# Last down step of a decoder layer: row sums inside VectorE's additions, sums of squares on ScalarE, matmuls over all eight PSUM banks

### What does this kernel compute?

```python
h = _layernorm(ALPHA * x + mix, ln1_g, ln1_b)
ff = (jax.nn.silu(h @ w_gate) * (h @ w_up)) @ w_down
out = _layernorm(ALPHA * h + ff, ln2_g, ln2_b)

def _layernorm(x, g, b):
    mu = mean(x); var = mean(square(x - mu))
    return (x - mu) * rsqrt(var + LN_EPS) * g + b
```

### What does the change do?

Matmul units of the last step go over all eight banks. Each addition is one `scalar_tensor_tensor` with a row sum as a second output. ScalarE squares each quarter of the residual and gives the sum of squares. Five small VectorE operations make minus the mean and minus the variance from them. ScalarE's program takes the first square of tile p+1 ahead of Ln of tile p. The last two stores share one semaphore.

```diff
 def dn_bank(m):
+    if m >= DN_LAST:
+        return (4 + m - DN_LAST) % 8
     return 4 + m % 2 if m < DN_WIDE else 4 + (m - DN_WIDE) % 4
+def dn_before(m):
+    if DN_LAST + 4 <= m < DN_LAST + 8:
+        return None
+    return max([x for x in range(m) if dn_bank(x) == dn_bank(m)], default=None)
...
-                    if m >= 4:
-                        e.wait_ge(f_ad.sem, f_ad.at[m - 2 if m < DN_WIDE + 2 else m - 4])
-                    elif m >= 2:
-                        e.wait_ge(f_ad.sem, f_ad.at[m - 2])
+                    if dn_before(m) is not None:
+                        e.wait_ge(f_ad.sem, f_ad.at[dn_before(m)])
...
-            for p, t in enumerate(LAST_ORDER[:8]):
...
+            def ln2_squares(p, i):
+                t = LAST_ORDER[p]
                 q, R = p % 4, OWN_TILES[t][1]
+                x = [x for x in range(34) if dn_tile(x, True)[1] == t][i]
+                e.wait_ge(f_ad.sem, f_ad.at[DN_LAST + x])
+                for col in columns(dn_tile(x, True)[0], t):
+                    n = 4 * p + col
+                    if n >= 2:
+                        e.wait_ge(y_sq.sem, y_sq.at[n - 2])
+                    e.activation(out=sgt[n % 2][:R], in_=resid[t][:R, 512 * col:512 * (col + 1)], func=AF.Square,
+                                       bias=0.0, scale=1.0, accum_out=mom[q][:R, 1, col:col + 1]).then_inc(y_sq.sem)
+
+            for p, t in enumerate(LAST_ORDER):
+                q, R = p % 4, OWN_TILES[t][1]
+                for i in range(1 if 1 <= p < 8 else 0, 2 if p == 0 else 4):
+                    ln2_squares(p, i)
+                if p < 7:
+                    ln2_squares(p + 1, 0)
+                ln2_rstd(p)
+                if p < 8:
+                    e.wait_ge(y_rs.sem, y_rs.at[p])
+                    act(sm_[q][:R, 1:2], mv_[q][:R, 0:1], AF.Copy, scale=sm_[q][:R, 0:1]).then_inc(y_nb.sem)
+                    e.wait_ge(y_nb.sem, y_nb.at[p])
+                    act(resid[t][:R], resid[t][:R], AF.Identity, scale=sm_[q][:R, 0:1], bias=sm_[q][:R, 1:2]).then_inc(y_xn.sem)
...
+            def add_last(m, n, t, q):
                 R = OWN_TILES[t][1]
+                e.wait_ge(f_dn.sem, f_dn.at[m])
+                for i, col in enumerate(columns(n, t)):
+                    rs = resid[t][:R, 512 * col:512 * (col + 1)]
+                    ins = e.scalar_tensor_tensor(out=rs, in0=ps[64 * i:64 * i + R, dn_bank(m), :], scalar=1.0, in1=rs,
+                                                 op0=ALU.mult, op1=ALU.add, accum_out=mom[q][:R, 0, col:col + 1])
+                ins.then_inc(f_ad.sem)
+
+            def ln2_moments(p, m):
+                q, R = p % 4, OWN_TILES[LAST_ORDER[p]][1]
                 e.wait_ge(f_ad.sem, f_ad.at[m])
+                e.wait_ge(y_sq.sem, y_sq.at[4 * p + 3])
+                e.tensor_reduce(out=msum[q][:R], in_=mom[q][:R], axis=mybir.AxisListType.X, op=ALU.add).then_inc(y_bn.sem)
+                e.wait_ge(y_bn.sem, y_bn.at[p])
+                scalar(msum[q][:R], msum[q][:R], -1.0 / D, ALU.mult).then_inc(y_ag.sem)
+                e.wait_ge(y_ag.sem, y_ag.at[p])
+                scalar(mv_[q][:R, 0:1], msum[q][:R, 0:1], 0.0, ALU.add)
+                scalar(msum[q][:R, 0:1], msum[q][:R, 0:1], msum[q][:R, 0:1], ALU.mult, msum[q][:R, 1:2], ALU.add).then_inc(y_vr.sem)
+                e.wait_ge(y_vr.sem, y_vr.at[p])
+                scalar(mv_[q][:R, 1:2], msum[q][:R, 0:1], 0.0, ALU.min).then_inc(y_mv.sem)
...
-                    add_down(*units[0], t)
-                    for i in range(1, len(units)):
-                        add_down(*units[i], t)
-                        ln2_stats(*units[i - 1], t, q)
+                    for i in range(len(units)):
+                        add_last(*units[i], t, q)
                         if i == 2:
                             ln2_gain(p - 1)
-                    ln2_stats(*units[-1], t, q).then_inc(y_bn.sem)
-                    e.wait_ge(y_bn.sem, y_bn.at[p])
-                    e.bn_aggr(out=mv_[q][:R, :], in_=stt_[q][:R].rearrange("p a b -> p (a b)")).then_inc(y_ag.sem)
-                    e.wait_ge(y_ag.sem, y_ag.at[p])
-                    if p < 8:
-                        scalar(sm_[q][:R, 3:4], mv_[q][:R, 0:1], -1.0, ALU.mult).then_inc(y_mv.sem)
+                    ln2_moments(p, units[-1][0])
```

More of the change, by code:

```diff
@@ L152 @@
 DN_WIDE = 102
+DN_LAST = 34 * (NFG - 2)
 LN1_READY = {0: 3, 4: 6, 6: 8}
@@ L389, in build_nc @@
         sgt = [misc[:, 4096:4608], misc[:, 4608:5120]]
+        mom = [stt_[i][:, 0:2, 0:4] for i in range(4)]
+        msum = [stt_[i][:, 2, 0:2] for i in range(4)]
         scT = misc[:, 4608:4864].rearrange("p (j s) -> p j s", j=8)
@@ L484, in build_nc @@
         n_xn = ln_xn.part(0, 9); n_T = sig("n_T", range(9)); n_ea = sig("n_ea", range(9))
-        n_bf = sig("n_bf", range(9)); n_gs = sig("n_gs", range(19)); n_bs = sig("n_bs", range(17)); y_bl = sig("y_bl", range(2)); n_ag = ln_ag.part(NLN, 9); y_ag = ln_ag.part(NLN + 9, 9); n_g = n_gs.part(0, 9); n_b = n_bs.part(0, 9)
+        n_bf = sig("n_bf", range(9)); n_gs = sig("n_gs", range(19)); n_bs = sig("n_bs", range(17)); y_bl = sig("y_bl", range(2)); n_ag = ln_ag.part(NLN, 9); y_ag = ln_ag.part(NLN + 9, 9); y_vr = sig("y_vr", range(9)); n_g = n_gs.part(0, 9); n_b = n_bs.part(0, 9)
         gu = range(12 * NFG); dn = range(N_DN)
@@ L488, in build_nc @@
         f_dn = sig("f_dn", dn); f_ad = sig("f_ad", dn)
-        ld_s3 = [sem("ld_s3%d" % i) for i in range(4)]; st_s3 = [sem("st_s3%d" % i) for i in range(4)]; st_y2 = [sem("st_y2%d" % i) for i in range(2)]
+        ld_s3 = [sem("ld_s3%d" % i) for i in range(4)]; st_s3 = [sem("st_s3%d" % i) for i in range(4)];
         u_km = sig("u_km", range(16)); u_kv = sig("u_kv", range(16)); u_de = sig("u_de", range(16)); u_S = sig("u_S", range(16))
         y_bn = ln_bn.part(NLN + 9, 9); y_mv = ln_mv.part(NLN, 9); y_lg = ln_lg.part(NLN + 9, 9); y_rs = ln_rs.part(NLN + 9, 9)
-        y_nb = ln_nb.part(NLN, 9); y_xn = ln_xn.part(9, 10); y_g = n_gs.part(9, 10); y_b = n_bs.part(9, 8)
+        y_nb = ln_nb.part(NLN, 9); y_xn = ln_xn.part(9, 10); y_g = n_gs.part(9, 10); y_sq = sig("y_sq", range(36)); y_b = n_bs.part(9, 8)
         st_y = sem("st_y")
@@ L1164, in scalar_program, with ln2_rstd @@
                     act(cout, ps[:32, 6:8, :].rearrange("p b c -> p (b c)"), AF.Copy).then_inc(f_c2)
-            for p, t in enumerate(LAST_ORDER[:8]):
+            def ln2_squares(p, i):
+                t = LAST_ORDER[p]
                 q, R = p % 4, OWN_TILES[t][1]
[L1167 to L1172, removed]
+                x = [x for x in range(34) if dn_tile(x, True)[1] == t][i]
[6 more added lines that the diff above has]
+                                       bias=0.0, scale=1.0, accum_out=mom[q][:R, 1, col:col + 1]).then_inc(y_sq.sem)
+            def ln2_rstd(p):
+                q, R = p % 4, OWN_TILES[LAST_ORDER[p]][1]
+                e.wait_ge(y_mv.sem, y_mv.at[p])
+                act(sm_[q][:R, 2:3], mv_[q][:R, 1:2], AF.Ln, scale=-1.0, bias=LN_EPS).then_inc(y_lg.sem)
+                e.wait_ge(y_lg.sem, y_lg.at[p])
+                act(sm_[q][:R, 0:1], sm_[q][:R, 2:3], AF.Exp, scale=-0.5).then_inc(y_rs.sem)
+            for p, t in enumerate(LAST_ORDER):
[10 more added lines that the diff above has]
+                    act(resid[t][:R], resid[t][:R], AF.Identity, scale=sm_[q][:R, 0:1], bias=sm_[q][:R, 1:2]).then_inc(y_xn.sem)
         def vector_program(e):
@@ L1581, in add_down @@
                 ins.then_inc(f_ad.sem)
-            def ln2_stats(m, n, t, q):
+            def add_last(m, n, t, q):
                 R = OWN_TILES[t][1]
-                e.wait_ge(f_ad.sem, f_ad.at[m])
-                for col in columns(n, t):
-                    ins = e.bn_stats(out=stt_[q][:R, col, :], in_=resid[t][:R, col * 512:(col + 1) * 512])
-                return ins
+                e.wait_ge(f_dn.sem, f_dn.at[m])
[5 more added lines that the diff above has]
+            def ln2_moments(p, m):
+                q, R = p % 4, OWN_TILES[LAST_ORDER[p]][1]
+                e.wait_ge(f_ad.sem, f_ad.at[m])
+                e.wait_ge(y_sq.sem, y_sq.at[4 * p + 3])
[7 more added lines that the diff above has]
+                scalar(mv_[q][:R, 1:2], msum[q][:R, 0:1], 0.0, ALU.min).then_inc(y_mv.sem)
             def ln2_gain(p):
@@ L1609, in down_last @@
                     units = [(first + x, dn_tile(x, True)[0]) for x in range(34) if dn_tile(x, True)[1] == t]
-                    add_down(*units[0], t)
-                    for i in range(1, len(units)):
-                        add_down(*units[i], t)
-                        ln2_stats(*units[i - 1], t, q)
+                    for i in range(len(units)):
+                        add_last(*units[i], t, q)
                         if i == 2:
                             ln2_gain(p - 1)
-                    ln2_stats(*units[-1], t, q).then_inc(y_bn.sem)
-                    e.wait_ge(y_bn.sem, y_bn.at[p])
```

(9 more changed lines are left out.)

### Where does the old version spend its time?

The page is one execution under the profiler, slowest core; times in us unless marked ns, Lnnn a source line. Parts: engine busy times, 40 slices in busy tenths (PEclk is TensorE's granted clock), DMA queues, the critical chain, the costliest instruction groups (busy, mean ns, idle before and its releaser), DMA issues.

```text
span 1816.9 us, 27948 instructions; the slowest of 8 cores (1807.2 to 1816.9 us)
## 1 busy us (share of the span) xinstructions
PE 1755.4 (97%) x10913; PEld 1000.5 (55%) x10913; DVE 900.1 (50%) x1294; ACT 394.8 (22%) x712; POOL 232.7 (13%) x174
## 2 busy tenths in 40 slices
PE   7999999999999989989999999999999999999995
PEld 3454666666666644456464555555555555555642
DVE  7993455444444487871435444442333333242178
ACT  2453564333333210261000000000000000000022
POOL 1001111111111000027000000000000000000024
PEclk9999999999999999999999999999999999999998
DMA  9642998998889798445859595855463736364613
GB/s 211 162 127 26 93 81 72 75 76 74 70 72 77 116 241 158 44 47 70 128 96 163 95 170 108 148 73 78 62 88 53 93 48 92 55 85 60 104 49 148
DMA packets 286233, 176.57 MB, mean 97 GB/s; under 512 B 142923, under 2 KB 275203, under 8 KB 281157
## 3 DMA queue, kind: packets, MB, share of 16 engines
q0 software_dynamic: 245552, 115.35, 55.9%
q1 hardware_dynamic: 40257, 59.01, 10.9%
q10 hardware_dynamic: 296, 0.41, 0.1%
HBM read 272.14 MB, written 17.97 MB: 160 GB/s over the span
## 4 chain that ended last, share of the span: by engine, by line
PE 84%; DVE 6%; issue 4%; DMA 4%; ACT 2%; DVEq 0%; ACTq 0%; POOL 0%; POOLq 0%
PE ps L733 19%; PE ps L827 18%; PE ps L822 18%; PE ps L864 14%; PE ps L776 5%; PE ps L550 4%; PE ps L712 3%; DVE arC L1184 2%; DMA arB<-w_o 2%; DVE stt L1190 1%; ACT arC L877 1%; DMA slots<-w_up 1%; PE ps L664 1%; DMA cst<-consts 1%; DVE arC L1176 1%
## 5 line engine op out<-in xcount | busy, mean ns | idle before, releaser
L733 PE MATMUL ps<-arB,slots 128*128 128x363 bf16 (+1 forms) x2304 | 373.1, 318 | 0.0
L1176 DVE TENSOR_TENSOR arA<-misc,ps 128x363 bf16<-128x363 f32 (+1 forms) x132 | 70.4, 533 | 531.8 <-ACT misc L877 531.8
L733 PEld LDWEIGHTS ps<-arB,slots 128*128 128x128 bf16 x2304 | 221.6, 98 | 128.2 <-issue 9.1
L877 ACT ACTIVATE misc<-ps 128x363 f32<-128x363 f32 (+3 forms) x157 | 73.7, 472 | 862.8 <-PE ps L827 859.2
L1176 DVE TENSOR_TENSOR arC<-arC,ps 128x512 f32<-128x512 f32 x320 | 218.1, 686 | 60.1 <-PE ps L864 50.4
L864 PE MATMUL ps<-slots,arA 128*128 128x512 bf16 (+1 forms) x936 | 219.4, 379 | 12.9 <-DVE arC L1176 6.8
L827 PE MATMUL ps<-arB,slots 128*128 128x363 bf16 (+1 forms) x1296 | 213.0, 318 | 2.8 <-DMA slots<-w_up 2.8
L822 PE MATMUL ps<-arB,slots 128*128 128x363 bf16 (+1 forms) x1200 | 197.4, 318 | 2.6 <-ACT arB L877 2.2
L827 PEld LDWEIGHTS ps<-arB,slots 128*128 128x128 bf16 x1296 | 126.6, 98 | 76.2 <-issue 3.2
L822 PEld LDWEIGHTS ps<-arB,slots 128*128 128x128 bf16 x1200 | 116.0, 98 | 71.6 <-issue 5.2
L864 PEld LDWEIGHTS ps<-slots,arA 128*128 128x128 bf16 (+1 forms) x936 | 79.9, 98 | 133.6 <-issue 56.8
(11 more groups left out here) (181 smaller groups left out, 1689.5 us busy)
## 6 DMA issues: line engine op xcount, KB each, us to landing
slots<-w_in POOLq DMA_DIRECT2D x55, 512.0 KB, 11.1
arC<-xo SPq DMA_DIRECT2D x16, 1024.0 KB, 9.2
slots<-w_up POOLq DMA_DIRECT2D x13, 1024.0 KB, 11.6
slots<-w_down POOLq DMA_DIRECT2D x13, 1024.0 KB, 13.5
slots<-w_gate POOLq DMA_DIRECT2D x12, 1024.0 KB, 16.1
arA<-w_gate POOLq DMA_DIRECT2D x9, 1024.0 KB, 16.2
arC<-xp SPq DMA_DIRECT2D x8, 1024.0 KB, 9.8
arA<-w_up POOLq DMA_DIRECT2D x8, 1024.0 KB, 11.9
```

Source lines behind the costliest of these rows:

```text
L733: ins = e.matmul(ps[:, own_bank(kind, j, gi), 0:c1 - c0], lhsT=wv[:, k, :], rhs=xnT[:, k, c0:c1], start=(k == 0), stop=(k == KC - 1))
L877: return e.activation(out=out, in_=in_, func=func, bias=bias, scale=scale)
L1176: return e.tensor_tensor(out=out, in0=in0, in1=in1, op=op)
```

### What were the times without the change?

| | |
|---|---|
| median of 3 runs | 1815.1 us (1814.43 to 2054.68) |
| profiled execution, slowest core | span 1816.9 us (its time is the span; cores 1807.2 to 1816.9) |
| busy over the span | PE 97%, DVE 50%, ACT 22%, POOL 13% |
| last down step | starts at about 1733.6 us, last matmuls at about 1799 us |
| 1740 to 1760 us, busy | PE 18.66, DVE 17.66, ACT 7.59, POOL 7.81 us |
| 1780 to 1790 us, busy | PE 9.05, DVE 9.54, ACT 2.81, POOL 5.86 us |
| 1800 to 1810 us, busy | PE 0.00, DVE 9.47, ACT 2.51, POOL 5.75 us |

### What happened to the run time?

New time over old: 1.016, so slower.

The kernel after the change takes 1845.35 us (median of 4 runs, 1843.87 to 1890.67) against 1814.87 us before: a ratio of 1.016, 95% interval 1.0145 to 1.0175. It is slower by 1.6%, about 29 us. The forecast was 1827 us.

A forecast was written before the change was run, and what follows sets the result against it. A tile-to-tile ring, not TensorE, was taken to bound the last down step: 7 turns x 1.7 = 11.9 us, plus some 0.2 us for the last two, on 1815.1 gave 1827 us, 8 in 10 between 1818 and 1836.

The forecast's parts named there:

- The step that failed: Last down step, between last addition and Ln: four small dependent VectorE steps at 0.25 us spacing plus a small extra, 1.1 us.
- the ring: Last down step: tile-to-tile chain of additions, statistics, ScalarE work and gain multiply sets the pace; 7.99 us, growing by 1.7.
- TensorE was held not to set it: Last down step: a tile's 32 matmuls take 6.8 us, TensorE shows 7.24 of each 8.0; eight banks alone bring nothing.
- The stretch from the last addition's end to Ln: Part of each turn that the change touches: 1.92 us before, 3.6 us predicted after.
- Writing out ScalarE's sum: Within the last quarter's square on ScalarE: estimated 0.2 us, part of a 0.9 us term.
- ScalarE's order: First square of tile p+1 ahead of tile p's Ln: waits 0.7 us for the next addition and takes 0.9.
- near 1807 us: Faster case: only if the next tile's first square didn't hold up Ln; no chance of its own given.
- the 2 us of VectorE work saved per tile: VectorE in the last down step: the saved 2 us per tile become idle time ahead of the gain multiply.
- The tail: End of the kernel, behind the last moments: unchanged.
- The rival: Square and Ln want different tables: two 1.28 us loads every turn add 20 us, 1848 us; no chance of its own given.

### Why was the prediction wrong?

**The main cause.** The kernel became slower by 1.6%, and nearly two thirds of that, 18.0 of 29 us (4.5 us either way), is one small VectorE step that waits for GpSimd. The change scales two sums per partition in one `tensor_scalar` on 128x2 f32 while GpSimd adds the bias to the tile before. The step took 2.8 us on eight tiles, ending within 0.1 us of the end of GpSimd's 4.5 us addition, and 0.16 us on the one tile where GpSimd was idle. Written as two operations on one number each it took 0.21 us beside the running addition, and the kernel's ratio to before fell from 1.016 to 1.0061. Left as it was, with GpSimd's addition moved behind it, it took 0.17 us, and the ratio was 1.0086. So the instruction is not slow by itself, nor are its inputs late: it waits for the addition. What the two engines share no run shows by itself. By the Trainium skill, "SBUF — State Buffer", section "Who interferes with whom", VectorE and GpSimd share one pair of SBUF ports, `tensor_scalar` can enter the modes that use it, and whoever comes second "fully blocks". The trace agrees: 2.8 us beside the addition, 0.17 us without it. "VectorE: DVE Perf Modes" of the Trainium skill, section "What auto-detection actually checks", lists what puts an operation into such a mode: a single source, source and destination in SBUF, and an outermost non-unit dimension that is even or equal in both. The step on two numbers meets this, and it waited; that the steps on one number did not wait is what the runs show.

**The step that failed** is the price of VectorE's small steps, "four small dependent VectorE steps at the 0.25 us spacing of such a step". The spacing came from an operation on one number per partition, and it was carried over to one on two numbers that ran beside GpSimd's addition; GpSimd stands in no term of the sum. That one term cost 2.6 us more in each turn. The trace of before held two hints: the bias addition starts as each gain multiply ends and lasts 4.5 us, so the new steps had to fall inside it; and on the last tile the first pair of operations over its two halves took 4.58 us beside such an addition, the second pair 2.47 us without one.

**The rest of the ring was sized well.** The prediction let a ring set the pace: a tile's last addition, its statistics, ScalarE's Ln to normalisation, the gain multiply, and the next tile's last addition, 7.99 us a turn before. TensorE was held not to set it: with the eight banks alone the ratio to before was 0.9996, and TensorE's earlier end changed nothing. The ring was to grow by 1.7 us. With the scaling written as two one-number operations, so without the wait for GpSimd, a turn took 9.64 us, 1.65 more than before. The stretch from the last addition's end to Ln was put at 3.6 us; in that kernel it runs from 1761.1 to 1764.7, also 3.6. Writing out ScalarE's sum was estimated at 0.2 us and took 0.186. That kernel is slower than before by 0.61%, 11 us (7.6 to 14.7), where 12.1 were forecast.

**ScalarE's order** was named as a cost of 1.6 us a turn (next addition 0.7, first square 0.9). Taking Ln ahead of the next tile's first square, with the one-number operations kept, gave back 1.31 us a turn and 7.4 us in all. But the forecast that the kernel would then be faster than before, near 1807 us, was wrong: it stayed at a ratio of 1.0020. The prediction's own sum did not give that gain: 3.6 less 1.6 leaves 2.0 us from the last addition's end to Ln, where the kernel before took 1.92. Even in the better order Ln starts 0.34 us later behind the last addition than with the moments. And the 2 us of VectorE work saved per tile became idle time before the gain multiply, since from Ln to the end of the gain multiply is a chain of its own: 5.47 us before, and 5.47 us with Ln taken first.

**The tail** was said to be unchanged. The first pair of operations on the last tile's halves became 2.1 us shorter, because the last moments now end behind GpSimd's addition and the pair no longer meets it.

**The rival.** The strongest way to a clearly slower kernel was to be a pair of table loads for Square and Ln in every turn, 1848 us. The time came near that, at 1845.35 us, but by chance: there is one table load in the stretch, as before.

### What carries over to other kernels?

Before a small VectorE operation is priced from its like, see what GpSimd is doing at that moment: an operation on two f32 numbers per partition waited up to 2.8 us for the end of a 4.5 us addition, and splitting it into two on one number each took the wait away. Work taken from a busy engine buys nothing when the ring between engines, and not its sum of busy time, sets the pace: here each tile's sums of squares moved to ScalarE, and from a tile's last addition to Ln it took no less than with the moments (2.94 us from the addition's start against 2.60, in the best order that was run). In a ring, what an engine's program puts ahead of the next link counts; a square meant to fill idle time cost 1.31 us a turn.

### What did the runs show of the hardware that was not expected?

- Two-input VectorE operations on SBUF wait for GpSimd's addition as well, and GpSimd's addition, being first, keeps its 4.5 us: with that addition moved behind the next tile's moments, a 128x2048 multiply took 3.54 us in place of 2.29 when the addition still had 1.4 us to run. Additions that read PSUM and SBUF took 0.68 us beside it as elsewhere.
- TensorE's granted clock fell in the kernel after, where TensorE waited for banks. It stood at full clock (2.4 GHz) until TensorE had paused for 3.29 us. The four matmuls behind the pause were still 0.22 us apart; those from 1765.45 to about 1768.8 us were about 0.42 us apart, which is the 1.2 GHz level. Timeline of the kernel after, TensorE, and below it the busy time of the same engine (window, its us, busy us, granted clock, DMA share, GB/s):

```profile
1764.57 1.09 PE L874 MATMUL ps<-slots,arA 128*128 128x512 bf16 x4 [3.29 <-DVE arC L1622]
1765.45 1.06 PE L874 MATMUL ps<-arA 128*128 128x512 bf16 x2
...
1767.16 1.84 PE L874 MATMUL ps<-slots,arA 128*128 128x512 bf16 x4
1768.84 0.60 PE L874 MATMUL ps<-arA 128*128 128x512 bf16 x2
```

```profile
1750.00:1760.00 10.00, 9.95 (x47) 1.00 0.26 55
1760.00:1770.00 10.00, 6.71 (x24) 0.83 0.25 105
1770.00:1780.00 10.00, 6.44 (x23) 0.78 0.25 106
```

It cost nothing, since TensorE was ahead: VectorE's 32 additions of the prompt tiles have 0.0 us of idle time before them, and the last matmul starts at 1809.69 us, 35 us before the end. With the scaling written as two one-number operations TensorE's longest wait was 1.50 us, and the granted clock was 1.00 in every 10 us up to 1800; its last matmul starts at 1801.36.
